# Spreading side work over the two block-1 attention stages of a fused two-model kernel

## What was changed

In softmax attention the row turning is split into six groups of eight matmuls and done at steps 5, 7, 9, 11, 16 and 17, and the mix of the pooled tokens at steps 14 and 16. GpSimd takes the far differences after the low keys of group 1, the pooling after group 2 and the far products after group 3; ScalarE takes the far exponentials at step 11. In gated linear attention the near pairs leave out the quarter of each 8 by 8 block that the causal mask drops anyway (it is set to zero once), so each operation becomes two smaller ones. The 15 state steps become one copy and one scan. The 24 slots and the six turning groups are placed anew, with the last four slots behind the norm's matmuls. The Silu of the gates moves from this stage to the eviction in the input projection. The linear stage now takes its far factors from the stage ahead.

```diff
-                        nc.scalar.activation(M.prj[:, LATER_TILES[n], :], M.ps[:, n % 3, :], ACT.Copy,
+                        gate = T_RB <= LATER_TILES[n] < T_RB + 2
+                        nc.scalar.activation(M.prj[:, LATER_TILES[n], :], M.ps[:, n % 3, :],
+                                             ACT.Silu if gate else ACT.Copy,
                                              scale=B_DK ** -0.5 if LATER_TILES[n] == T_QB else 1.0
                                              ).then_inc(evicted, 1)
...
-    def turn(self, pe):
-        for t in range(3 * KD):
-            pe.wait_ge(self.row_copied, t // 4 + 1)
-            last = pe.matmul(self.columns[:, 2 * t:2 * t + 2], self.row[:, t * P:(t + 1) * P],
-                             self.M.const1[:, F_PICK:F_PICK + 2], start=True, stop=True)
-        last.then_inc(self.columns_done, 1)
+    def turn(self, pe, groups=range(3 * KD // 4)):
+
+        for g in groups:
+            pe.wait_ge(self.row_copied, g + 1)
+            for t in range(4 * g, 4 * g + 4):
+                last = pe.matmul(self.columns[:, 2 * t:2 * t + 2], self.row[:, t * P:(t + 1) * P],
+                                 self.M.const1[:, F_PICK:F_PICK + 2], start=True, stop=True)
+            last.then_inc(self.columns_done, 1)
 
     def store(self, dve):
-        dve.wait_ge(self.columns_done, 1)
+        dve.wait_ge(self.columns_done, 3 * KD // 4)
...
+    def use(self, sems):
+        self.far_cleared, self.far_diff, self.far_exped, self.far_done = sems
+
+    def differences(self, pool):
+        g, decay = self.nc.gpsimd, subs(self.M.decay[:])
+        ends = decay[:, :, R - 1:SUB - 1:R]
+        g.memset(self.keys[:], 0.0).then_inc(self.far_cleared, 1)
+        g.tensor_tensor(self.queries[:], decay[:, :, R:SUB].rearrange("p c (a r) -> p c a r", r=R),
+                        ends.unsqueeze(3).broadcast_to([P, NSUB, BLOCKS - 1, R]), ALU.subtract
+                        ).then_inc(self.far_diff, 1)
+        pool.wait_ge(self.far_cleared, 1)
+        for a in range(1, BLOCKS):
+            g.tensor_tensor(self.keys[:, a - 1, :, 0:a * R], ends[:, :, a - 1:a].broadcast_to([P, NSUB, a * R]),
+                            decay[:, :, 0:a * R], ALU.subtract).then_inc(self.far_diff, 1)
+        g.tensor_tensor(self.q_state[:], self.M.prj[:, T_QB, :], self.M.eb[:], ALU.mult)
+
+    def exponentials(self, act):
+        for a in range(BLOCKS):
+            act.wait_ge(self.far_diff, a + 1)
+            x = self.keys[:, a - 1, :, 0:a * R] if a else self.queries[:]
+            self.nc.scalar.activation(x, x, ACT.Exp, scale=1 / TAU).then_inc(self.far_exped, 1)
+
+    def factors(self, pool):
+        g = self.nc.gpsimd
+        q, k = subs(self.M.prj[:, T_QB, :]), subs(self.M.prj[:, T_KB, :])
+        pool.wait_ge(self.far_exped, 1)
+        g.tensor_tensor(self.queries[:], self.queries[:], q[:, :, R:SUB].rearrange("p c (a r) -> p c a r", r=R),
+                        ALU.mult).then_inc(self.far_done, 1)
+        for a in range(1, BLOCKS):
+            pool.wait_ge(self.far_exped, a + 1)
+            x = self.keys[:, a - 1, :, 0:a * R]
+            g.tensor_tensor(x, x, k[:, :, 0:a * R], ALU.mult).then_inc(self.far_done, 1)
+        pool.wait_ge(self.far_done, BLOCKS)
...
+    TURN_AT = {5: 0, 7: 1, 9: 2, 11: 3, 16: 4, 17: 5}
+    MIX_AT = {14: 0, 16: 1}
...
+    def turned_columns(self, pe, x):
+
+        if x in self.TURN_AT:
+            g = self.TURN_AT[x]
+            self.modulation.turn(pe, range(g, g + 1))
 
     def products(self, pe, x):
         if 2 * x < S_ADA:
             self.modulation.products(pe, (2 * x, 2 * x + 1))
+        if x in self.MIX_AT:
+            i = self.MIX_AT[x]
+            pe.wait_ge(self.modulation.row_copied, S_ADA // 4)
+            pe.wait_ge(self.pooled, 1)
+            if i:
+                pe.wait_ge(self.mix_taken, i)
+            pe.matmul(self.M.ps[:, 5, :], self.M.par[:, Q_POOL + i * P:Q_POOL + (i + 1) * P], self.w[:, i, :],
+                      start=True, stop=True).then_inc(self.mixed, 1)
...
-    def pool_tokens(self, pool):
-        pooled_tokens(self.nc, self.M, pool, self.u, self.v, self.w, self.pool_step).then_inc(self.pooled, 1)
-
-    def turn_and_mix(self, pe):
-        self.modulation.turn(pe)
-        pe.wait_ge(self.pooled, 1)
-        for i in range(2):
-            last = pe.matmul(self.M.ps[:, i, :], self.M.par[:, Q_POOL + i * P:Q_POOL + (i + 1) * P],
-                             self.w[:, i, :], start=True, stop=True)
-        last.then_inc(self.mixed, 1)
+        if x == 11:
+            self.far.exponentials(act)
+
+    def pool_tokens(self, pool, g):
+        if g == 1:
+            self.far.differences(pool)
+        if g == PAIRS1 - 1:
+            self.far.factors(pool)
+        if g == 2:
+            pooled_tokens(self.nc, self.M, pool, self.u, self.v, self.w, self.pool_step).then_inc(self.pooled, 1)
+
+    def take_mix(self, dve, x):
+
+        if x - 1 in self.MIX_AT:
+            i = self.MIX_AT[x - 1]
+            dve.wait_ge(self.mixed, i + 1)
+            self.nc.vector.tensor_scalar(self.M.hT[:, 6 + i, 0:S], self.M.ps[:, 5, :],
+                                         self.M.par[:, Q_PS + i:Q_PS + i + 1], None, ALU.mult
+                                         ).then_inc(self.mix_taken, 1)
...
-                if side:
-                    side.pool_tokens(pool)
+                    if side:
+                        side.pool_tokens(pool, g)
...
+                        if side:
+                            side.turned_columns(pe, x)
...
-                if side:
-                    pe.wait_ge(exped, 2 * X)
-                    side.turn_and_mix(pe)
...
+                    if side:
+                        side.take_mix(dve, x)
...
+    wedges = ((0, R // 2, R // 2), (R // 2, R, R))
...
+                slots = lambda a, b: modulation.products(pe, range(a, b))
+                columns = lambda a, b: modulation.turn(pe, range(a, b))
+
+                def near_summed(a):
+                    pe.wait_ge(times_q, 2 * (a + 1))
+                    for i in range(R):
+                        x = F_SUM + SUB - 1 - (a * R + i)
+                        last = pe.matmul(subs(M.ps[:, 4, :])[:, :, a * R:(a + 1) * R], const1[:, x:x + P],
+                                         pair[:, a, i], start=i == 0, stop=i == R - 1)
+                    last.then_inc(summed, 1)
+
...
+                slots(0, 4)
+                columns(0, 1)
+                near_summed(0)
+                slots(4, 6)
+                near_summed(1)
+                slots(6, 8)
+                near_summed(2)
+                near_summed(3)
+                slots(8, 10)
                 pe.wait_ge(sums_copied, 1)
-                pe.wait_ge(far_done, blocks)
-                pe.wait_ge(state_step, NSUB)
-                for m in range(QT):
-                    last = turned_with_far(m)
-                last.then_inc(att_summed, 1)
-                modulation.products(pe, range(cuts[5], cuts[6]))
+                pe.wait_ge(gained_copied, 1)
+                turned_with_far(0)
+                turned_with_far(1)
+                slots(10, 12)
+                turned_with_far(2)
+                turned_with_far(3).then_inc(att_summed, 1)
+                slots(12, 14)
+                columns(1, 3)
                 pe.wait_ge(att_copied, QT)
-                pe.wait_ge(q_decayed, 1)
-                for m in range(QT):
-                    last = weighted(m)
-                last.then_inc(out_done, 1)
-                modulation.products(pe, range(cuts[6], cuts[7]))
+                pe.wait_ge(scanned, 1)
+                weighted(0)
+                slots(14, 16)
+                weighted(1)
+                weighted(2)
+                slots(16, 18)
+                weighted(3).then_inc(out_done, 1)
+                columns(3, 4)
+                slots(18, 20)
                 for i in range(2):
                     pe.wait_ge(squared, i + 1)
                     for m in range(QT):
                         last = pe.matmul(M.ps[:, 4, 2 * (QT * i + m):2 * (QT * i + m) + 2], sq[:, i, m * P:(m + 1) * P],
                                          const1[:, F_B64:F_B64 + P:64], start=True, stop=True)
                 last.then_inc(square_sum, 1)
+                columns(4, 5)
                 pe.wait_ge(inverted, 1)
                 for i in range(2):
                     for m in range(QT):
@@ -1668,58 +1761,46 @@
                             last = pe.matmul(M.ps[half(x), i, m * P:(m + 1) * P],
                                              rstd[:, i, m, x:x + 1].broadcast_to([P, 64]), ident, start=True, stop=True)
                     last.then_inc(spread, 1)
-                modulation.turn(pe)
+                slots(20, 24)
+                columns(5, 6)
...
+                g.memset(pair[:, :, 0:R // 2, :, R // 2:R], 0.0).then_inc(cleared, 1)
+                g.memset(fade[:, :, 0:1], 0.0).then_inc(faded, 1)
```

(138 more changed lines are left out.)

52 lines of the change are left out of this document (13 added, 39 removed).

## The program it belongs to

```python
def gla_chunked(q, k, v, log_a):
    ...
    def step(state, inp):
        qq, kk, vv, gg = inp
        b = jnp.cumsum(gg, axis=2)
        o_inter = jnp.einsum('bhcd,bhde->bhce', qq * jnp.exp(b), state)
        diff = b[:, :, :, None, :] - b[:, :, None, :, :]
        decay = jnp.exp(jnp.where(tri[:, :, None], diff, -jnp.inf))
        att = jnp.einsum('bhid,bhjd,bhijd->bhij', qq, kk, decay)
        o_intra = jnp.einsum('bhij,bhje->bhie', att, vv)
        b_last = b[:, :, -1:, :]
        new_state = state * jnp.exp(b_last[:, :, 0, :, None]) + jnp.einsum(
            'bhcd,bhce->bhde', kk * jnp.exp(b_last - b), vv)
        return new_state, o_inter + o_intra
...
    o_b = rms_norm(o_b, gla_norm_g).reshape(nbat, S, B_VWIDTH)
    o_b = (o_b * jax.nn.silu(rb.astype(jnp.float32))).astype(x.dtype)
    o_c = multiscale_pool(uc, w_pool, pool_scale)
```

## Where the time went without the edit

| what | value |
|---|---|
| median time of three runs | 3543.83 us |
| the profiled execution, its time | 3546.82 us |
| its span | 3545.0 us |
| PE busy, share of the span | 3276.3 us, 92% |
| DVE / ACT / POOL busy | 1534.1 / 1343.9 / 1157.7 us |
| mean granted TensorE clock of the run | 0.954 |
| first layer, 245 to 260 us: PE busy, granted clock | 14.14 us, 0.59 |
| first layer, 260 to 317 us: PE / DVE / ACT / POOL busy, granted clock | 42.29 / 29.22 / 18.81 / 16.93 us, 0.77 |
| second layer, 1020 to 1080 us: PE busy, granted clock | 48.31 us, 0.67 |

### Its profile

How to read it: one execution, slowest core, us unless ns; L and a number is a source line. 1 busy time by engine, 2 the same in 40 slices (tenths; PEclk the granted TensorE clock), 3 DMA queues, 4 the chain that set the end, 5 groups by cost and what they waited for, 6 DMA issues and landing times. The chain is left out here.

```text
span 3545.0 us, 52405 instructions
## 1 busy us (share of the span) xinstructions
PE 3276.3 (92%) x20940; PEld 2666.5 (75%) x20940; DVE 1534.1 (43%) x2677; ACT 1343.9 (38%) x2441; POOL 1157.7 (33%) x624
## 2 busy tenths in 40 slices
PE   7988999999989999999999999988999987799998
PEld 6855788777657787888788888867778766688687
DVE  4954344216852444031267320147423338743374
ACT  3342333223432333242266222247322226724363
POOL 3522444445332443423200232223234412225202
PEclk9987999999978999989999999999999989999999
DMA  4344222223442222222100111110112200012102
GB/s 140 111 148 155 83 91 94 92 79 119 153 148 95 80 93 89 98 67 84 54 2 2 48 66 60 54 46 20 48 48 84 84 26 1 1 48 95 54 2 72
DMA packets 80664, 260.01 MB, mean 73 GB/s; under 512 B 11808, under 2 KB 13600, under 8 KB 80416
## 3 DMA queue, kind: packets, MB, share of 16 engines
q1 hardware_dynamic: 80416, 256.58, 21.0%
HBM read 239.24 MB, written 2.10 MB: 68 GB/s over the span
## 5 line engine op out<-in xcount | busy, mean ns | idle before, releaser
L148 PE MATMUL ps<-hs,WS 128*128 128x512 f32 (+1 forms) x8352 | 1710.8, 366 | 33.6 <-POOL WS L139 21.5
L148 PEld LDWEIGHTS ps<-hs,WS 128*128 128x128 f32 x8352 | 1420.7, 189 | 334.8 <-POOL WS L139 33.2
L139 POOL TENSOR_TENSOR WS<-W,WS 128x1024 fp32r<-128x1024 f32 x336 | 817.4, 2434 | 1480.0 <-ACT WS L132 1480.0
L132 ACT CAST WS<-W 128x1024 fp32r<-128x1024 f32 x336 | 351.4, 1047 | 653.1 <-PE ps L148 523.8
L1466 ACT ACTIVATE prob<-ps,low 128x768 f32<-128x768 f32 (+4 forms) x320 | 223.7, 701 | 195.7 <-DVE low L1536 193.6
L998 PE MATMUL ps<-kk,qq 64*128 64x256 f32 (+3 forms) x2064 | 224.0, 345 | 71.2 <-ACT prob L1202 33.6
L998 PEld LDWEIGHTS ps<-kk,qq 64*128 64x128 f32 x2064 | 165.8, 194 | 139.0 <-issue 74.3
L148 PE MATMUL ps<-WS,hs 128*128 128x512 f32 (+2 forms) x1248 | 236.1, 350 | 6.8 <-POOL WS L139 3.6
L1536 DVE TENSOR_REDUCE low<-ps 128x1 f32<-128x768 f32 (+4 forms) x320 | 216.6, 702 | 58.4 <-PE ps L998 54.0
L148 PE MATMUL ps<-glu,WS 128*128 128x512 f32 x1056 | 240.6, 390 | 0.0
L148 PEld LDWEIGHTS ps<-WS,hs 128*128 128x128 f32 x1248 | 203.0, 189 | 39.2 <-POOL WS L139 7.3
(11 more groups left out here) (271 smaller groups left out, 3216.0 us busy)
## 6 DMA issues: line engine op xcount, KB each, us to landing
W<-in_stream_dram SPq DMA_DIRECT2D x432, 512.0 KB, 3.5
swap<-prj SPq DMA_DIRECT2D x168, 64.0 KB, 2.5
band<-in_bias_band_dram SPq DMA_DIRECT2D x8, 512.0 KB, 3.5
prj<-prj SPq DMA_DIRECT2D x64, 64.0 KB, 2.9
xT<-in_x_dram SPq DMA_DIRECT2D x4, 512.0 KB, 8.3
W<-in_stream_dram SPq DMA_DIRECT2D x1, 2048.0 KB, 13.3
out_dram<-xT SPq DMA_DIRECT2D x8, 256.0 KB, 2.8
xT<-in_ctx_dram SPq DMA_DIRECT2D x1, 1024.0 KB, 6.2
```

Of the source, the lines that this page charges most:

```text
L132: nc.scalar.copy(WS[:, j % 2, 0, :], M.W[:, (pos + j) % RING, :]).then_inc(high, 1)
L139: nc.gpsimd.tensor_tensor(WS[:, j % 2, 1, :], M.W[:, (pos + j) % RING, :], WS[:, j % 2, 0, :], ALU.subtract).then_inc(split, 1)
L148: last = pe.matmul(out, a(i), b(j), start=start and n == 0, stop=stop and n == 2)
```

## Forecast, written ahead of the run

It took engine chains to limit the softmax stage, and a near chain with weights between to limit the linear stage. Softmax 12 plus linear 39 less Silu 3 gave 48 us saved, so about 3497 us, range 3478 to 3516.

## Timing with the edit

Change in run time: -1.0%.

The changed kernel takes 3501.81 us (median, 3496.64 to 3506.48) beside 3541.15 us before; the ratio is 0.9895, with a 95% interval of 0.9871 to 0.9919. It is faster by about 39 us, and the time lies in the predicted range, 5 us above the predicted 3497. All executions compared in this document are fast ones.

A forecast was written before the change was run, and what follows sets the result against it.

The forecast's parts named there:

- The largest term: Linear stages of block 1: first layer 74 to 56 us, 18 saved, a little more in the second, 39 in all.
- The softmax stage, 6 us a layer: Softmax stage: spreading turning and mixing saves 10 us, less about 3 for the held-up last group and 1 for other costs.
- GpSimd holding up the last group by 3 us: Softmax stage: GpSimd pools tokens ahead of the last group's low keys, delaying that group by about 3 us.
- The start of the far matmuls: Linear stage, first layer: matmuls behind the pairs start about 20 us in, instead of 29.
- GpSimd out of VectorE's way: Linear stage: with smaller pairs and no state steps, brings the start of the matmuls behind the pairs to about 20 us.
- these waits, 10.9 us: Linear stage, first layer: TensorE's waits for weights, 10.9 us, were to shrink partly.
- Turning fills gaps in the linear stage: Linear stage: turning, alone in the last 10 us before, fills gaps; part of the estimated 18 us saved, no separate size.
- The last loads hold the stage open: Linear stage's end: with the last four products near the end, the final weight loads hold it open about 4 us.
- Silu at eviction, 1.5 us a layer: Input projection: Silu at eviction may cost 1.5 us a layer for table loads.

## Looking back

### Why the prediction was right, and where its reasons were not

**The main cause.** The largest part of the gain, 17 to 23 of 39 us by the two runs told here, is the new placing of the 24 weight slots (a slot is one streamed block of 512 KB of weights with the matmuls on it) between the matmuls of the linear-attention stage. Before, 16 of the 24 slots stood ahead of the matmuls that turn the near sums and add the far products, and a ring of four slots could not bring them in time. With the old order of slots and turning put back and all else of the change kept, the kernel took 3525.0 us instead of 3501.8, those matmuls started 28.7 to 29.0 us into the stage instead of 18.7 to 21.2, and TensorE waited 11.2 us for weights in the first layer instead of 0.4. With only the new slot places in the kernel before, it took 3521.0 us beside 3537.9, and the stage 65.3 and 67.3 us instead of 75.1 and 80.3. Fewer waits also went with faster matmuls: between the old and new kernel 8.7 and 12.8 us of the stage's 15 and 19 us are TensorE's busy time, at a mean granted clock of 0.81 instead of 0.70 and 0.65. The forecast had no term for that. The order does not need it, though: in the first layer the run with the old order had the same clock (0.82) and its stage was still 9.7 us longer, 6.9 us of it idle time.

**The time: right, in part by luck.** Forecast 3497 us, measured 3501.8; forecast a gain of 48 us, measured 39. The linear stages gave 34 us and not 39, and the softmax stages 9.7 and not 12; that the switch of ScalarE's table cost nothing, where 3 us were forecast, made up for part of it. The largest term had a right start time for a wrong reason, as told below.

**The softmax stage, 6 us a layer: right in sum, off in its parts.** The forecast was a tail of 15 us, in which rows are turned into columns and the pooled tokens mixed, shrunk to 5, less 4 us lost in the steps. Measured: 6.2 and 3.5 us saved. Up to the start of the last scores the steps lost 1.4 us in the first layer and 8.3 us in the second; what follows was 7.7 and 11.7 us shorter. It was not shorter still, because two turning groups (1.7 us each) and a mix (2.1 us) stood on the path there, at half clock in the first layer. With turning and mixing put back behind the last step the kernel took 3512.9 us, so this part is worth about 11 us. The traces of the kernel before and of its two variants in the linear stage alone agree: their softmax stages average 74.9 us, those of the four traces with the new softmax stage 69.9 us.

**GpSimd holding up the last group by 3 us: wrong size, and another way.** The forecast put the delay on the last group's low keys, which now wait for the pooling. In the first layer pooling did push them to 230.2 us, and the scores of step 12 began right behind them at 230.3 us; but that step came only 0.8 us later against the one before it than in the old kernel, and two steps later the two kernels were level again (234.98 and 234.88 us). In the second layer the same step came 5.0 us later (8.5 us behind the one before it, against 3.5), and not by the keys, which were done 4.5 us ahead of it. From the timeline of the changed kernel:

```profile
960.18 2.38 POOL L902 TENSOR_TENSOR w<-w,prj 128x1024 f32<-128x1024 f32 x1
960.64 2.46 DVE L1046 SCALAR_TENSOR_TENSOR qq<-prj,qq 128x512 fp32r<-128x512 f32 x1
963.88 1.61 PE L872 MATMUL ps<-const,row 128*128 128x2 f32 x8 [1.84 <-DVE hT L1601]
```

VectorE's operation for the last group's queries took 2.46 us beside GpSimd's last pooling product, where it takes 0.69 us in the old kernel; VectorE's next results came late, TensorE stood idle for 1.84 us, and its granted clock was then near 0.50 for about 6 us (0.53 from 964 to 966 us, 0.50 from 966 to 970). The traces of the changed kernel and of the three variants that keep its softmax stage have this operation at 2.0 to 2.8 us in four of eight stages; there the last scores began 53.1 to 57.4 us into the stage, in the others 50.7 to 53.4, and in the kernel before 47.9 and 49.3.

**The start of the far matmuls (those that turn the near sums and add the far products) at 20 us: right number, wrong cause.** Measured: 18.7 and 21.2 us. It was put down to smaller pairs, to GpSimd out of VectorE's way and to the dropped state steps. That is the step that failed. The lighter arithmetic under the old order left the start at 28.7 us or more (29.3 and 30.1 before), because the sixteenth slot was not there; the old arithmetic under the new order of slots and turning brought it to 24.0 us. Only behind the order does the arithmetic count for this start: the remaining 3 to 5 us. Over the whole stage it adds about 3 us a layer (64.0 and 63.4 us with the order alone, 60.2 and 61.4 with both). Under the old order it made the stage 69.9 and 78.0 us instead of 75.1 and 80.3, but TensorE's idle time in it stayed near 15 us (14.9 and 14.9 before, 15.5 and 13.6 then), so most of that came with the clock. The old kernel's trace already held the answer: a wait of 2.6 us for weights stood right ahead of these matmuls, when sums and states had been ready for more than 3 us.

```profile
280.97 4.71 DVE L1752 SCALAR_TENSOR_TENSOR state<-state,prj,ps 128x64 f32<-128x64 f32 x15
287.01 0.57 ACT L1720 COPY sums<-ps 128x512 f32<-128x512 f32 x1
290.09 1.06 PE L851 MATMUL ps<-W,cond 128*32 128x512 f32 x8 [2.59 <-DMA W<-in_stream_dram]
```

The forecast let these waits, 10.9 us, shrink in part; they all but vanished (0.4 us in the first layer, none in the second), and that was the larger effect.

**Turning fills gaps in the linear stage: wrong.** With all six turning groups put back at the stage's end, the kernel took 3500.7 us, no different. The middle of the new stage has hardly a gap (TensorE is busy for 39.6 of the 40 us from 265 to 305), so the 48 small matmuls are paid wherever they stand; at the end they ran in 5.7 us and hid part of the last weight loads (3.2 us of idle time behind them instead of 6.5). They had cost 10.4 us there before, at half clock.

**The last loads hold the stage open: right, mis-sized.** Forecast 4 us, measured 6.5 and 7.2 us of idle TensorE, of which 1.3 us stood at the stage's end before the change too. That explains about 1 of the 4 us by which the first layer's stage, 60.2 us, is longer than the forecast 56. Turning that filled no gap may be part of the rest; its share was not measured alone. With the last four slots moved ahead of the norm's spread the idle time was 2.3 us and the stage 57.3 and 55.3 us.

**Silu at eviction, 1.5 us a layer: did not appear.** The load of the activation table, 1.28 us, is there, but ScalarE had 3.9 us of idle time between two weight blocks, and its work on the blocks on both sides of the load stays 5.44 us apart, as before, in both layers. The Trainium skill, "ScalarE: Activation LUTs", section "What ACT_TABLE_LOAD costs", gives about 1283 ns for the load itself and about 1380 ns for a drain. The trace agrees on the load. The drain is not seen in the first layer: the load starts 0.02 us after the operation before it ends, and the activation 0.01 us after the load ends.

**What stays open.** No run set the clock by itself. The same code ran its linear stage in 69.9 us at a clock of 0.82 in one layer and 78.0 us at 0.68 in the other, so some microseconds of every stage difference above may be the clock's own course; the softmax stage's new code took 68.0 to 74.9 us, so its 6.2 and 3.5 us are known to a few microseconds only. About 5 us of the difference between the profiled spans lie outside the two stages and were not traced to a cause.

### What to carry to other kernels

When products fed by a shallow ring are fitted between other work, count how many slots stand ahead of each step of the chain and when the ring can have brought them; if that comes after the step's data, making the data faster buys little (here 0.3 and 1.5 us of the step's start). A block of small matmuls at a stage's end is not waste by itself: look whether it hides loads that the stage must wait for anyway. Spread it only where the engine is idle. In the last steps, where everything is on the path, it is paid in full; whether it does better elsewhere was not tried here. And when work moves to another engine, look which operations it will now run beside.

### What the runs showed of the hardware that was not expected

- GpSimd's far operations took half as long in the softmax stage. On the same shapes the query and key differences, the state queries, and the query and key products took 1.69, 4.70, 2.25, 1.98 and 5.04 us (15.7 in all) beside VectorE's pair operations, which read two SBUF operands, and 0.86, 1.75, 1.28, 1.00 and 2.09 us (7.0) beside the softmax stage's VectorE work, which mostly has an operand in PSUM. VectorE's pair products likewise spread from 1.22 to 2.29 us for 1024 elements while GpSimd ran. The Trainium skill, "GPSIMD Engine Reference", section "1. Specifications", names this contention with VectorE instructions that have two SBUF inputs; both traces agree. The slowing is seen on VectorE too: its operation for the last group's queries, 0.69 us in the old kernel, took 2.04 to 2.77 us in four stages in which it began behind GpSimd's last pooling product, and ended 0.55 us behind it each time.
- The scan took 2.27 us for 1024 elements, beside 1.22 us for the fastest plain two-operand product of that size. The Trainium skill, "DVE: opcode table, instruction layouts, handler registers and perf-mode slots", section "6. Datapath and trigger behaviour", says that the built-in scan runs at half throughput; the trace agrees. It still replaces 4.7 us of state steps.
- The 48 turning matmuls took 10.4 us at a granted clock of 0.50 (1.2 GHz) in the old kernel and 5.66 us at 0.97 where they stood alone at the end of the new stage. In the old kernel the clock read 0.80 from 300 to 304 us, with TensorE busy 2.7 of the 4 us, then 0.50 up to 312 us with TensorE busy throughout, 0.92 from 312 to 316 us with TensorE busy 0.6 of 4 us, and about 0.50 again from there to the end of the turning. From 288 to 292 us it had stayed at 1.00 with TensorE busy only 1.9 of 4 us. What made it fall is not shown by any run.
